# Sink matmuls of an attention pair in 32 rows each, adjacent and first in their accumulations

## The diff under test

The sink matmuls of both halves of a pair now stand directly behind one another, ahead of the value matmuls. Each reads the 32 rows of `zo` and `es4` that hold its group's row, not all 128. They start the accumulations (start flag set), and the last value matmul ends them. Both output banks are taken from the pool ahead of them. The scheduler is told the duration of 256 columns for a sink matmul, not 512.

```diff
+                    ods = [opool.get() for _ in range(2)]
+                    for hf in range(2):
+                        n = 2 * np_ + hf
+                        mm(ods[hf].ap[:, :], zo[32 * n:32 * n + 32, n, :], es4[32 * n:32 * n + 32, :], True, False,
+                           [constB], ods[hf].buf, 256)
                     for hf in range(2):
                         n, lo = 2 * np_ + hf, hf * 64
                         qs = q_t[t % 2][lo:lo + 64, np_, :].rearrange("p (g t) -> p g t", g=4)[:, :, b * 128:(b + 1) * 128]
                         qbuf = qB[t % 2][n][b]
-                        od = opool.get()
+                        od = ods[hf]
                         for ii, (tk, kb, pair) in enumerate(pts):
-                            mm(od.ap[:, :], v_t[tk % 3][:, (kb % 4) * 4 + n, :], pair[hf].ap[:, :], ii == 0, False,
-                               [vB[tk % 3][kb % 4], pair[hf].buf], od.buf, 512)
-                        mm(od.ap[:, :], zo[:, n, :], es4[:, :], False, True, [constB], od.buf, 512)
+                            mm(od.ap[:, :], v_t[tk % 3][:, (kb % 4) * 4 + n, :], pair[hf].ap[:, :], False,
+                               ii == len(pts) - 1, [vB[tk % 3][kb % 4], pair[hf].buf], od.buf, 512)
```

## The computation

```python
s = jnp.einsum('bqngd,bknd->bngqk', qb, kb).astype(jnp.float32) * scale
s = jnp.where(valid[None, None, None], s, NEG_INF)
m = jnp.maximum(jnp.max(s, axis=-1, keepdims=True), sink_f)
p = jnp.exp(s - m)
denom = jnp.sum(p, axis=-1, keepdims=True) + jnp.exp(sink_f - m)
p = (p / denom).astype(vb.dtype)
return jnp.einsum('bngqk,bknd->bqngd', p, vb)
```

## Baseline

| | |
|---|---|
| time, median of 3 runs | 3351.49 us (3349.93 to 3362.05) |
| the profiled execution's own time, and its span on the slowest core | 3377.57 us, 3376.0 us |
| spans of the 8 cores | 3318.7 to 3376.0 us |
| TensorE matmuls | 3060.6 us busy (91% of the span), 14792 of them |
| VectorE; ScalarE | 1874.5 us (56%); 1881.3 us (56%) |
| share of the chain of waits that is TensorE | 73% |
| mean granted TensorE clock of that core | 0.956 |
| sink matmuls (`ps<-es,zo`) | 128 |
| score matmuls (`ps<-q,k`, 64 rows) | 368 |

### Profiler output for the unedited kernel

The page is one execution under the profiler, slowest core; times in us unless marked ns, Lnnn a source line. Parts: engine busy times, 40 slices in busy tenths (PEclk is TensorE's granted clock), DMA queues, the critical chain, the costliest instruction groups (busy, mean ns, idle before and its releaser), DMA issues.

```text
span 3376.0 us, 52431 instructions; the slowest of 8 cores (3318.7 to 3376.0 us)
## 1 busy us (share of the span) xinstructions
PE 3060.6 (91%) x14792; PEld 1429.8 (42%) x14792; DVE 1874.5 (56%) x3590; ACT 1881.3 (56%) x3641; POOL 422.9 (13%) x795
## 2 busy tenths in 40 slices
PE   4788999998999899899999889999899889998995
PEld 1223344343443344333443334434343456655663
DVE  5554743656536663656743675466763566366742
ACT  3568545455447654375646665555545775445741
POOL 1001011112112101101111110111001110121102
PEclk8789999999999999999999999999999999999997
DMA  7476898989987756745666756555556655665554
GB/s 166 106 178 148 196 247 230 201 222 214 221 215 197 209 175 183 215 130 170 183 193 155 185 176 191 173 157 172 162 155 178 174 160 161 183 182 180 158 162 127
DMA packets 306361, 606.75 MB, mean 180 GB/s; under 512 B 39586, under 2 KB 62114, under 8 KB 306082
## 3 DMA queue, kind: packets, MB, share of 16 engines
q1 hardware_dynamic: 237410, 422.97, 42.8%
q0 software_dynamic: 68672, 180.43, 23.8%
HBM read 535.35 MB, written 116.13 MB: 193 GB/s over the span
## 4 chain that ended last, share of the span: by engine, by line
PE 73%; DMA 12%; ACT 4%; DVE 4%; issue 4%; POOL 1%; SPq 0%; DVEq 0%; ACTq 0%; POOLq 0%
PE ps L311 73%; DMA gs<-hd 3%; DMA gc<-hd 2%; DVE x_ L324 2%; DMA w<-bgu 1%; DMA gc<-xT 1%; DMA yT<-x_ 1%; DMA w<-bd 1%; ACT rs L320 1%; ACT rec L320 1%; DMA w<-wgu 1%; DMA wq<-bv 1%; ACT L320 1%; DMA gs<-xT 1%; DVE gc L334 1%
## 5 line engine op out<-in xcount | busy, mean ns | idle before, releaser
L311 PE MATMUL ps<-x_,w 128*128 128x512 bf16 (+7 forms) x8064 | 1701.7, 361 | 63.9 <-DVE act_ L324 20.2
L311 PEld LDWEIGHTS ps<-x_,w 128*128 128x128 bf16 x8064 | 786.7, 99 | 872.7 <-issue 167.3
L311 PE MATMUL ps<-act_,w 128*128 128x512 bf16 (+6 forms) x3744 | 820.4, 359 | 18.3 <-DMA w<-bd 10.3
L334 DVE SCALAR_TENSOR_TENSOR gc<-gs,cst_sb,gc 128x512 f32<-128x512 f32 (+10 forms) x1018 | 658.0, 652 | 178.8 <-ACT gc L320 124.8
L311 PEld LDWEIGHTS ps<-act_,w 128*128 128x128 bf16 x3744 | 359.4, 98 | 377.0 <-issue 54.9
L320 ACT ACTIVATE gs<-ps 128x512 f32<-128x512 f32 (+4 forms) x396 | 215.3, 547 | 409.2 <-PE ps L311 407.7
L320 ACT ACTIVATE gc<-gs,cst_sb 128x512 f32<-128x512 f32 (+6 forms) x468 | 312.3, 671 | 85.6 <-DVE gs L324 57.1
L324 DVE TENSOR_TENSOR act_<-act_,ps 128x512 bf16<-128x512 bf16 (+5 forms) x396 | 246.5, 626 | 178.3 <-ACT act_ L320 98.4
L320 ACT ACTIVATE act_<-gc 128x512 bf16<-128x512 f32 (+5 forms) x396 | 227.8, 578 | 179.0 <-DVE gc L334 167.6
L320 ACT ACTIVATE sq<-ps 128x512 bf16<-128x512 f32 (+7 forms) x288 | 157.9, 548 | 271.0 <-PE ps L311 269.6
L311 PE MATMUL ps<-sq,ones 128*128 128x512 bf16 (+7 forms) x504 | 186.5, 376 | 90.0 <-ACT gs L320 53.0
(11 more groups left out here) (81 smaller groups left out, 2106.6 us busy)
## 6 DMA issues: line engine op xcount, KB each, us to landing
w<-bgu SPq DMA_DIRECT2D x616, 256.0 KB, 3.1
w<-bd SPq DMA_DIRECT2D x224, 256.0 KB, 3.4
w<-bin SPq DMA_DIRECT2D x168, 256.0 KB, 3.0
hd<-x_ POOLq DMA_DIRECT2D x128, 256.0 KB, 6.3
w<-wgu POOLq DMA_DIRECT2D x88, 256.0 KB, 7.0
bgu<-w SPq DMA_DIRECT2D x88, 256.0 KB, 5.5
w<-bd SPq DMA_DIRECT2D x112, 192.0 KB, 3.2
wq<-bqk SPq DMA_DIRECT2D x70, 256.0 KB, 3.9
```

What stands on the lines that cost most here:

```text
L311: return lambda e: e.matmul(out, lhsT=lhsT, rhs=rhs, start=start, stop=stop)
L334: return lambda e: e.scalar_tensor_tensor(out=out, in0=in0, scalar=scalar, in1=in1, op0=o0, op1=o1)
```

## A guess before measuring

The prediction took in-order TensorE, busy 91% of the span and 73% of the chain of waits, as the bound. Split sink pairs add 18 us there, about 13 reaching the end, giving 3363 us, range 3343 to 3380.

## Timing with the edit

New time over old: 1.0064, so slower.

The changed kernel is slower. Its four timed runs have a median of 3403.61 us (3374.6 to 3839.26), those of the kernel before 3350.71 us. It is 1.0064, with an interval of 1.0032 to 1.0095, or about 3372 us. A second set of runs gave 1.0078 (1.0040 to 1.0116).

What follows compares the result with a forecast made beforehand.

Steps and rivals of the forecast that it cites:

- the price of a change of height: Around 32-row sink matmuls on TensorE: height change paid on each side, 0.43 us net for a pair, 0.42 for a single.
- A pair that runs together saves nothing, as two changes of height cost the slot that it saves.: Adjacent sink matmuls on TensorE: both lie within 0.39 us, but net cost is 0.43 us, exactly two full slots.
- A split pair costs 0.84 us instead of 0.43.: Sink matmuls standing apart on TensorE: each pays its own height changes, 0.42 us net, as a single score matmul does.
- Two thirds of the 64 pairs are split, 43 x 0.42 = 18 us more TensorE time.: Sink pairs in TensorE's order: if split mostly like the score pairs, 18 us more TensorE time.
- The reason given: Sink pairs split because each matmul waits for its bank, freed by its half's exponential; those two end 0.6 us apart.
- Of 18 us some 13 reach the end.: Added TensorE time: first blocks fall where the engine has slack, so about 13 us reach the end.
- The shifted schedule adds some noise.: Static schedule of the changed kernel: its shift was expected to add some noise, with no size given.
- The shorter end of each accumulation: Sink taken off the end of each accumulation: shortens a latency by 0.2 us that other work covers.
- On the other side: adjacent pairs with free loads, 3338 us.: Strongest opposing case: pairs stay adjacent, 32-row loads pay no height change, saving 64 x 0.21 = 14 us.

## Review

### Why the prediction was right, and where it was off

The forecast was 3363 us (3343 to 3380), slower but most likely within 0.5%; measured were 1.0064 of before, about 3372 us. A loss of over 0.5% had been given 0.4. The direction held, and so did the mechanism on which the sum rested, the price of a change of height. The size was too small by 9 us, and that it came so near is in part luck: too few split pairs, two causes without a term, and a share that reaches the end that was too large pulled in different ways.

In what follows, the mean span is the span averaged over the eight cores, as a difference to the kernel before (some 3333 us); the slowest core, which the time is, scatters more.

**The main cause.** Sink matmuls of 32 rows stand among matmuls of 128 rows, and each change of height costs TensorE 0.10 us: a single 32-row sink matmul takes 0.42 us where a full one takes 0.22. With the 32 rows alone, in the order of the kernel before, the mean span rose by 20.1 ± 1.3 us (ratio 1.0036, 1.0012 to 1.0061). With the changed kernel's order and full height, 17 to 20 of its 29 us were gone. So about two thirds of the mean loss is the height, in either order; if the two longest of the six runs behind the 29 us are left out (23 us), 11 to 14 of 23, between half and two thirds. The ratios of the slowest core, with their wider intervals, can't tell the shares apart: 1.0036 for the height alone, 1.0017 and 1.0061 for the order alone. The trace shows that the weights of a 32-row sink matmul are loaded no earlier than the matmul starts, where in full height the load starts 0.21 us ahead; no run tests whether this is the whole reason for the 0.10 us.

**The height works in two ways.** By an estimate, only about half of these 20.1 us is plain time on TensorE. With 32 rows the mean granted clock was lower, 0.9589 where the kernel before had 0.9616. With each span weighed by its clock, 10.3 ± 1.2 of the 20.1 us are left, and of the changed kernel's 29.0 us 10.2 ± 2.1. The rest comes with the clock. That the 32 rows lower it is shown by runs with the same order; why they do is open.

**The second cause.** The changed order alone, with sinks in full height, cost 9.0 ± 2.7 and 12.3 ± 2.5 us of mean span on two chips. The two parts add up within the noise: 20 + 10 beside the 29.0 ± 4.2 us of both together (23 without the two longest of its six runs). A part of this too comes with a lower clock (0.9600 for 0.9616, 0.9597 for 0.9618), 3.3 and 4.8 us are left without it. Which property of the order does it was not isolated: the place ahead of the value matmuls, the wait of each for its bank, or the other static schedule that follows from another assumed duration.

Point by point:

- *A pair that runs together saves nothing, as two changes of height cost the slot that it saves.* Right. The pair took 0.42 us in the changed kernel. With all 64 pairs made adjacent, the kernel took 1.0040 of before in 32 rows and 1.0033 in full height.
- *A split pair costs 0.84 us instead of 0.43.* Right: 0.42 for each single one.
- *Two thirds of the 64 pairs are split, 43 x 0.42 = 18 us more TensorE time.* Too few. In the changed kernel's order 110 of the 128 sink matmuls stand alone, so 55 pairs are split, 86%. Score matmuls and sinks next to one another do not help either, since 64 and 32 rows are different heights: two of them in a row took 0.73 us. Counted out in TensorE's order, the changed kernel has 6 slots fewer (a slot is the time of one full matmul, or of two low ones that run together) and 219 changes of height more, which at 0.213 and 0.103 us makes 21.3 us. Two thirds was a guess from how the score pairs stand; the sink pairs come apart more often. The reason given, that each waits for the exponential that frees its bank, was not tested; in the trace of core 3 the sinks waited 0.9 us for exponentials and 7.0 us for the output that VectorE writes (`q`), most of it before 252 us.
- *Of 18 us some 13 reach the end.* Less does. With the height alone changed the counts give 23.8 us (231 changes more), and 20.1 reached the mean span; but about half of that came with the lower clock, for which the sum had no term. Without it some 10 of the 23.8 us reached the end.
- *The shifted schedule adds some noise.* This is the step that failed. It was no noise but a loss of some 10 us, and in the sum it had no term. The shorter end of each accumulation, which the forecast took to be hidden, brought nothing that these runs show.
- *On the other side: adjacent pairs with free loads, 3338 us.* Neither condition held: 9 adjacent pairs of 64, and 0.10 us at each change. Even with every pair adjacent the time was above that of the kernel before.

### What to carry to other kernels

In these traces a matmul of fewer rows is no cheaper than a full one; it only gains if others of the same height run beside it, and each island of another height costs two changes, here 2 x 0.10 us, as much as one slot of 512 columns. So two matmuls side by side break even, and a split pair loses two slots, one for each half. Count the islands in the final instruction order, not in the source: where a list scheduler places operations by readiness, two that wait for different releases come apart, and gluing them makes the first wait for the second's release: with the pairs glued, in full height, the kernel lost 14.0 ± 2.3 us of mean span. And price a new order by itself: the same matmuls in another static order cost 0.3% here (9.0 and 12.3 of some 3333 us). Last, read the granted clock beside every difference of a few tenths of a per cent: by the estimate above, half of what the 32 rows cost by themselves came with it.

### What was not expected of the hardware

- The granted clock was lower with sinks of 32 rows, in each of the three orders. Averaged over all cores, it was 0.9616 in the kernel before and 0.9589 with 32 rows alone; 0.9600 (0.9597 in a second set of runs on another chip) in the changed order with full height and 0.9564 with 32 rows; and with the two sinks of a pair glued together 0.9618 in full height and 0.9593 in 32 rows, these two on different chips. The standard errors are 0.0002 to 0.0006. The fall of 0.0025 to 0.0036 of some 3340 us is 8 to 12 us of full clock, an estimate of its share in the measured differences. It helps to explain why TensorE's busy time on core 3 grew by 28.6 us (3046.70 to 3075.26) between two kernels that the counts of slots and changes put 20.0 us apart. The runs do not show what in the 32-row matmuls lowers it.
- The change from 64 to 32 rows costs as much as that from or to 128 rows: three changes and two slots for a score and a sink matmul in a row, 0.73 us.
